# Attention probabilities transposed by VectorE in 32x32 squares, attention products one gate step later

### What does this kernel compute?

```python
h = rmsnorm(x, g)                                     # 1024 x 1024
a_b, a_c, a_h, q, k, v, s_u, s_v, gate = split(h @ w_in + b_in)
y_a = a_b * causal_dwconv(a_c * a_h, conv_a_w)        # branch A
p = softmax_with_sink(q k^T - alibi)                  # branch B: 64 queries see 128 keys
y_b = p @ v                                           # 8 heads of 64
y_c = gelu(s_u) * spatial_mix(rmsnorm(gelu(s_v)))     # branch C
x = x + (sum_i sigmoid(gate_i) * (y_i @ w_branch_i)) @ w_out
x = x + (silu(conv(w_up rmsnorm(x))_g) * conv(...)_v) @ w_down
```

### What does the change do?

The ten transposes on TensorE and ScalarE's copy of their result out of PSUM are gone. VectorE transposes 32x32 squares from SBUF to SBUF instead: four steps, each of which takes 32 rows of `probs` and writes, in four instructions (one for each 32 keys), the squares of eight tiles, 256 elements on 32 partitions. The first step also writes those of the two halo tiles, in four instructions of 64 elements. A step follows each of the first four merges of stage C, so there are 20 instructions. `attend` goes from behind step 4 of stage C to behind step 5, and `attention_out` from behind merge 5 to behind merge 6.

```diff
@@ scalar
             for i in range(KD):
                 sigmoid(Z_GC, i, KD)
-                if i == 3:
-                    act.wait_ge(probs_turned, 1)
-                    act.activation(probs_t, banks(4, TILES * P), ACT.Copy).then_inc(probs_t_ready, 1)
@@ vector
+            turned = probs_t.rearrange("p (a b) -> p a b", b=P)
+
+            def turn_probs(step):
+
+                dve.wait_ge(probs_ready, 1)
+                rows = slice(step * SQUARE, (step + 1) * SQUARE)
+                for quadrant in range(P // SQUARE):
+                    keys = slice(quadrant * SQUARE, (quadrant + 1) * SQUARE)
+                    dve.transpose(turned[keys, 0:8, rows], tiles[rows, 0:8, keys]).then_inc(probs_t_ready, 1)
+                    if step == 0:
+                        dve.transpose(turned[keys, 8:TILES, rows], tiles[rows, 8:TILES, keys]).then_inc(probs_t_ready, 1)
...
             for i in range(KD):
                 merge(Z_GC, i, KD)
-                if i == 5:
+                if i < P // SQUARE:
+                    turn_probs(i)
+                if i == 6:
                     attention_out()
@@ tensor
-            def turn_probs():
-                pe.wait_ge(probs_ready, 1)
-                pe.wait_ge(ident_in, 16)
-                for t in range(TILES):
-                    cols = slice(t * P, (t + 1) * P)
-                    mm = pe.transpose(banks(4, TILES * P)[:, cols], probs[:, cols], ident)
-                mm.then_inc(probs_turned, 1)
-
             def attend():
 
-                pe.wait_ge(probs_t_ready, 1)
+                pe.wait_ge(probs_t_ready, (P // SQUARE) ** 2 + P // SQUARE)
...
                 product(Z_GC + 2 * i + 1, y_c, tiles=KB, ready=lambda k: (y_c_ready, k + 1))
-                if i == 2:
-                    turn_probs()
-                if i == 4:
+                if i == 5:
                     attend()
             pe.wait_ge(y_b_ready, 6)
```

More of the change, by code:

```diff
@@ L40 @@
 TILES = 10
+SQUARE = 32
 BLOCK = KD * P
@@ L276, in hybrid_layer @@
         probs_ready = sem("probs_ready")
-        probs_turned = sem("probs_turned")
         probs_t_ready = sem("probs_t_ready")
```

### Where does the old version spend its time?

How to read it: one execution, slowest core, us unless ns; L and a number is a source line. 1 busy time by engine, 2 the same in 40 slices (tenths; PEclk the granted TensorE clock), 3 DMA queues, 4 the chain that set the end, 5 groups by cost and what they waited for, 6 DMA issues and landing times.

```text
span 262.0 us, 5245 instructions; the slowest of 8 cores (260.2 to 262.0 us)
## 1 busy us (share of the span) xinstructions
PE 257.3 (98%) x2112; PEld 249.9 (95%) x2112; DVE 158.9 (61%) x410; ACT 81.4 (31%) x143; POOL 6.6 (3%) x22
## 2 busy tenths in 40 slices
PE   8989999999999999999999999999999999999995
PEld 8979999999999999999999999999999999999994
DVE  1550287755946451412123278888888888888784
ACT  2373215542511712111111373134133223403400
POOL 0000000000300000000002200000000000000000
PEclk9999999999999999999999999999999999999999
DMA  5999999999999989799999997999999999991002
GB/s 148 310 309 361 312 344 343 259 308 334 341 341 335 294 296 278 261 240 274 351 337 346 328 331 247 348 318 328 334 345 332 354 321 318 314 365 57 3 0 80
DMA packets 18647, 74.97 MB, mean 286 GB/s; under 512 B 1472, under 2 KB 1984, under 8 KB 18624
## 3 DMA queue, kind: packets, MB, share of 16 engines
q1 hardware_dynamic: 18624, 74.64, 86.5%
HBM read 74.11 MB, written 0.52 MB: 285 GB/s over the span
## 4 chain that ended last, share of the span: by engine, by line
PE 92%; DMA 5%; SPq 2%; issue 0%; DVE 0%
PE psum L837 71%; PE psum L1013 12%; PE psum L901 5%; DMA ring<-in_w_u 5%; SPq L366 1%; PE psum L884 1%; PE psum L849 1%; PE psum L956 0%; PE psum L968 0%; PE psum L934 0%; PE psum L914 0%; PE psum L1002 0%; SPq L373 0%; PE psum L919 0%; DVE scratch L821 0%
## 5 line engine op out<-in xcount | busy, mean ns | idle before, releaser
L837 PEld LDWEIGHTS psum<-scratch,ring 128*128 128x128 f32 x704 | 81.7, 190 | 1.6
L837 PE MATMUL psum<-scratch,ring 128*128 128x130 f32 x704 | 82.0, 274 | 0.0
L837 PE MATMUL psum<-h,ring 128*128 128x130 f32 (+1 forms) x640 | 76.7, 276 | 1.1 <-DMA ring<-in_w_u 1.1
L837 PEld LDWEIGHTS psum<-h,ring 128*128 128x128 f32 x640 | 73.8, 191 | 1.7 <-DMA ring<-in_w_u 1.5
L438 ACT ACTIVATE scratch<-psum,const_sb 128x130 f32<-128x130 f32 (+1 forms) x25 | 9.3, 374 | 51.8 <-PE psum L837 51.8
L564 DVE TENSOR_TENSOR split_lo<-ring,split_hi 128x2048 fp32r<-128x2048 f32 x11 | 25.1, 2284 | 0.0
L541 ACT ACTIVATE parts_hi<-scratch 128x128 fp32r<-128x128 f32 x22 | 6.8, 310 | 51.4 <-DVE scratch L810 51.4
L751 DVE TENSOR_TENSOR scratch<-psum,scratch 128x130 f32<-128x130 f32 x16 | 4.7, 293 | 29.6 <-PE psum L837 29.1
L432 ACT ACTIVATE split_hi<-ring 128x2048 fp32r<-128x2048 f32 x11 | 20.9, 1897 | 0.0
L1013 PE MATMUL psum<-split_hi,parts_hi 128*128 128x512 f32 (+1 forms) x46 | 19.3, 421 | 0.0
L1013 PE MATMUL psum<-split_lo,parts_hi 128*128 128x512 f32 (+1 forms) x46 | 17.8, 387 | 0.0
(11 more groups left out here) (142 smaller groups left out, 285.7 us busy)
## 6 DMA issues: line engine op xcount, KB each, us to landing
ring<-in_w_up SPq DMA_DIRECT2D x22, 1024.0 KB, 9.8
ring<-in_w_down SPq DMA_DIRECT2D x11, 1024.0 KB, 10.7
ring<-in_w_ga SPq DMA_DIRECT2D x8, 768.0 KB, 20.8
ring<-in_w_gc SPq DMA_DIRECT2D x8, 768.0 KB, 7.6
ring<-in_w_gb SPq DMA_DIRECT2D x8, 768.0 KB, 5.9
ring<-in_w_a SPq DMA_DIRECT2D x5, 1024.0 KB, 21.6
ring<-in_w_out SPq DMA_DIRECT2D x4, 1024.0 KB, 8.8
ring<-in_w_kq SPq DMA_DIRECT2D x5, 512.0 KB, 8.8
```

The costliest lines, as they stand in the source:

```text
L837: mm = pe.matmul(bank(z % 4, width), ring[:, n % RING, at + k * P:at + (k + 1) * P], moving[:, k, first:first + width], start=k == 0, stop ...
```

### How fast was the old version?

| | |
|---|---|
| time, median of 3 runs (lowest to highest) | 263.78 us (263.74 to 264.64) |
| the profiled execution: its time, span of its slowest core | 263.93 us, 262.0 us |
| spans of the 8 cores | 260.2 to 262.0 us |
| TensorE matmul (PE) busy | 257.3 us, 98% |
| VectorE (DVE) busy | 158.9 us, 61% |
| ScalarE (ACT) busy | 81.4 us, 31% |
| DMA queue q1, share of 16 engines | 86.5% |
| chain that ended last, by engine | PE 92%, DMA 5%, SPq 2% |
| TensorE's idle time, and what ended it | 1.1 us a weight load, 1.0 us a memset on GpSimd |

### Did it help?

The kernel needs nearly the same time, 0.33% less.

The changed kernel takes 263.19 us (median of 22 runs, 262.65 to 265.4) and the kernel before 264.25 us (median of 22 runs, 263.36 to 265.84): a ratio of 0.9967, with a 95% interval of 0.9954 to 0.9981. That is 0.33% faster, 0.87 us of 264.25, and by the interval between 0.5 and 1.2 us; the two medians lie 1.06 us apart. The profiled execution took 263.76 us, its slowest core a span of 261.7 us (259.2 to 261.7 us over the cores).

A forecast was written before the change was run, and what follows sets the result against it. TensorE was taken to bound the kernel through its chain of matmuls: 263.78 - 1.09 = 262.69 us, plus a 0.1 us charge for weight loading, gave 262.8 us, with a range of 262.4 to 264.5 us.

The forecast's parts named there:

- the price of a transpose: VectorE's transposes in stage C: a copy of 256 elements, 0.37 us, for long ones, 0.17 us for short; 2.1 us spare.
- the copy out of PSUM that ScalarE lost: ScalarE's copy out of PSUM, claimed to be on no chain.
- That the 1.09 us reach the end: TensorE's chain: ten transposes removed, 1.09 us; the 392 matmuls following without a break should carry it to the end.
- the break-even: VectorE's long transposes: break-even put at 0.50 us for each.
- The strongest way to a slower kernel: VectorE transposes at half a copy's rate, 0.75 us long, 0.25 us short: `attend` 4.3 us late, time about 267 us.
- The later end: Copies to `y_b` end at 111.43 us, stage B starts at 111.62 us; called tighter than the `attend` limit.
- the charge: Ahead of stage B: 0.1 us, as weight loading ahead of the matmul may want the semaphore sooner.
- the prediction's prices for late starts: Late `attend`: long transposes of 0.6 us give a 1.6 us stall, 264.3 us; 0.75 us give 4.3 us late, about 267.

### Why was the prediction right, but for the price of a transpose?

**The main cause.** Ten transposes left the engine whose instructions set the end. They took 1.09 us on TensorE's chain of waits, and from the first product with `y_c` to the last matmul the changed kernel is 1.09 us shorter on every one of the eight cores (167.64 against 168.73 us, to 0.01 us). With the transposes put back on TensorE and everything else left as changed, the stretch was 168.73 us again; with the attention products moved a step later and nothing else, it was 168.73 us too. So the whole gain is those ten instructions; the move brings none of it, and neither does the copy out of PSUM that ScalarE lost, which the prediction had rightly put on no chain.

**That the 1.09 us reach the end: right.** The prediction held that TensorE's matmuls set the end and that what leaves their chain shortens the kernel by as much. TensorE works on without an idle time from the first product with `y_c` to the last matmul, on every core, so nothing takes the time back. The runs show 0.87 us, by the interval 0.5 to 1.2 us, which holds 1.09. They show it less sharply than the traces because the slowest core sets the time, and cores come to this stage 88.7 to 91.3 us after the start in the two profiled executions. The prediction of 262.8 us belongs to a kernel before of 263.78 us, a ratio of 0.9963; measured was 0.9967, and with such an interval a match this close is chance.

**The price of a transpose on VectorE: too low.** The prediction had no transpose on VectorE to read. It took a long one, 256 elements, at 0.37 us from a row of two copies that lasted 0.74 us together, and a short one at 0.17 us; the sum, 8.5 us from the end of the first merge of the stage to the last transpose, left 2.1 us to spare ahead of the attention products. Measured were 9.8 us and 0.8 us to spare.

The two copies overlap in the trace: each took 0.41 us, and the second began 0.33 us after the first. A long transpose took 0.44 us, little more than a copy, but four of them in a row do not overlap and come every 0.46 us. The twelve long ones that stand so make 12 x (0.46 - 0.37) = 1.1 us of the 1.3 us that were missed. In the first step, where a short one (0.19 us) follows each long one, the short one begins 0.36 to 0.37 us after the long one.

Four squares done once more (1.88 us) left a wait of 1.15 us, so 0.73 us were spare. The prediction had put the break-even at 0.50 us for a long transpose; 0.73 us over sixteen put it at about 0.46 + 0.05 = 0.51 us. So the miss cost nothing because some spare time remained, and that it remained was luck in part: no row before the change showed what a transpose on VectorE takes.

The Trainium skill, "Vector Engine (DVE) Microarchitecture Reference", 3.8 (The reshape front-end and per-opcode configuration), has the 32x32 transpose "Pipelined to sustain one element per cycle per lane". The trace shows somewhat less than that: 192 elements more took 436 - 192 = 244 ns, 1.27 ns each, where a multiplication of 1280 elements took 1490 ns and one of 130 took 290 ns, 1.04 ns each.

**The strongest way to a slower kernel: did not come.** The prediction named a transpose at half the rate of a copy, 0.75 us for a long one, by which the attention products would start 4.3 us late and the kernel take 267 us. A long one took 0.44 us.

**The later end, copies to `y_b` ahead of stage B: right, and the charge came to nothing.** The prediction put the last copy 0.19 us ahead of the first product of stage B and charged 0.1 us, as the weight load ahead of that product might want the copy sooner. In the trace the copies ended 0.18 us ahead of the product, and TensorE did not wait. The weight load did begin ahead of the product, by 0.11 us, so the worry was in place and 0.07 us were left.

**What the move is for.** The change also puts the attention products one gate step later, and the prediction only checked that this place was late enough. With the attention products at their old place and VectorE transposing, TensorE waited 1.95 us for the last square, and on three of eight cores the granted clock fell to 0.50 afterwards; the stretch was 0.92 to 2.58 us longer than before the change. A late start can thus cost more than its wait, which the prediction's prices for late starts did not have. The move earns nothing by itself and is the condition for the gain.

### What carries over to other kernels?

Where one engine is busy from end to end, work is worth its time on that engine's chain, however much more it costs elsewhere, as long as the result still comes in time: 1.09 us of TensorE were bought here with about 7.7 us of VectorE (sixteen transposes at 436 ns, four at 192 ns). Cost the new work instruction by instruction against the moment at which its result is wanted, and move the reader back if it falls short; idle shares alone don't tell, as VectorE was idle for more than three quarters of an ordinary gate step (busy 0.59 of 2.7 us) and still too late by 1.95 us with the attention products at their old place. Where a gain is near the scatter of the runs, compare a stretch between two fixed instructions on all cores: it gave 1.09 us to 0.01 us where 22 runs gave 0.5 to 1.2 us. Price an instruction by the distance between two starts in a row like the one that is planned, not from a merged row of others: here the copies overlapped, and the long transposes in a row did not.

### What did the runs show of the hardware?

A wait on TensorE can cost more than its length. After 1.95 us without a matmul, in the middle of a stage that ran at a granted clock of 1.00, three of eight cores were granted 0.50 for some 3.4 us, and on one of them 16 matmuls took 3.71 us in place of 1.95 us; five cores with a wait as long kept 1.00, and so did all eight cores after a wait of 1.15 us. In a second execution with the long wait three cores again had the mean clock that such a stretch gives. The Trainium skill, "TensorE: Matmul & The Clock Gate", Part 1, calls the lower level of 1.2 GHz the state of an idle engine and the upper one of 2.4 GHz that of a busy one. The granted 0.50 and 1.00 of this trace are two such levels, but the engine was busy in all of the slow stretch (3.40 of 3.40 us): the idle time lay ahead of it.

For these 32-bit tiles, which have to cross all 128 partitions, TensorE is much the cheaper transposer by engine time: ten tiles in 1.09 us, and 1.23 us of ScalarE for the copy out of PSUM, against 7.7 us of VectorE for the same tiles in squares of 32 on 32 partitions. The Trainium skill, "VectorE: DVE Perf Modes", The three transpose paths, gives 390 ns on TensorE and 311 ns on VectorE for a 16-bit 128x128 block, where VectorE transposes each 32x32 block in its place. That is other work than here, where the squares change places too and the elements have 32 bits: the trace has 109 ns a tile on TensorE, in a row of ten, and 0.77 us a tile on VectorE.
